# Retention units: the last unit's values by plain transposes, and the high parts of rotated queries and keys by VectorE

**Profile.** The page is one execution under the profiler, slowest core; times in us unless marked ns, Lnnn a source line. Parts: engine busy times, 40 slices in busy tenths (PEclk is TensorE's granted clock), DMA queues, the critical chain, the costliest instruction groups (busy, mean ns, idle before and its releaser), DMA issues.

```text
span 1302.8 us, 17751 instructions
## 1 busy us (share of the span) xinstructions
PE 1281.3 (98%) x6644; PEld 1087.8 (83%) x6644; DVE 957.9 (74%) x1483; ACT 604.4 (46%) x981; POOL 335.5 (26%) x247
## 2 busy tenths in 40 slices
PE   8999999999999999999999999999999999999997
PEld 7788888778898888888888878888888988888887
DVE  7776655876786768888678888778885577787663
ACT  3533222221254346667422586754462477745541
POOL 0000200055420014655434221121015312221122
PEclk9999999999999999999999999999999999999999
DMA  9946666546636620111334311223632111212211
GB/s 290 275 149 194 194 194 194 155 144 189 216 82 184 202 83 21 41 54 49 97 124 136 114 65 66 76 69 107 170 103 106 65 66 65 84 60 85 67 64 65
DMA packets 54726, 155.18 MB, mean 119 GB/s; under 512 B 7152, under 2 KB 30832, under 8 KB 44016
## 3 DMA queue, kind: packets, MB, share of 16 engines
q1 hardware_dynamic: 54640, 154.04, 38.3%
HBM read 151.92 MB, written 2.10 MB: 118 GB/s over the span
## 4 chain that ended last, share of the span: by engine, by line
PE 86%; DVE 4%; issue 3%; SPq 3%; ACT 2%; DMA 1%; POOL 1%; DVEq 0%; POOLq 0%; ACTq 0%
PE bank L1066 25%; PE bank L1068 24%; PE bank L1067 24%; SPq L971 2%; PE bank L1442 2%; PE bank L1427 1%; PE bank L1446 1%; PE bank L1315 1%; PE bank L1626 1%; PE bank L1653 1%; PE bank L1651 1%; PE bank L1415 1%; PE bank L1414 1%; PE bank L1463 1%; PE bank L1461 1%
## 5 line engine op out<-in xcount | busy, mean ns | idle before, releaser
L1066 PE MATMUL bank<-h_lo,w_hi 128*128 128x512 f32 (+1 forms) x1048 | 400.9, 383 | 1.7 <-DVE k_both L2187 0.9
L1068 PE MATMUL bank<-h_hi,w_hi 128*128 128x512 f32 (+1 forms) x1048 | 396.2, 378 | 0.0
L1067 PE MATMUL bank<-h_hi,w_lo 128*128 128x512 f32 (+1 forms) x1048 | 396.1, 378 | 0.0
L2040 DVE TENSOR_TENSOR w_lo<-w_raw,w_hi 128x2048 fp32r<-128x2048 f32 (+2 forms) x88 | 199.9, 2271 | 68.0 <-ACT w_hi L1673 67.3
L1066 PEld LDWEIGHTS bank<-h_lo,w_hi 128*128 128x128 f32 x1048 | 197.2, 188 | 39.0 <-issue 2.9
L1068 PEld LDWEIGHTS bank<-h_hi,w_hi 128*128 128x128 f32 x1048 | 197.1, 188 | 37.1
L1067 PEld LDWEIGHTS bank<-h_hi,w_lo 128*128 128x128 f32 x1048 | 197.3, 188 | 36.0 <-issue 0.5
L1673 ACT ACTIVATE w_hi<-w_raw 128x2048 fp32r<-128x2048 f32 (+2 forms) x87 | 159.4, 1832 | 85.9 <-PE bank L1068 77.9
L2068 DVE SCALAR_TENSOR_TENSOR acc<-ada_raw,cond_four,acc 128x1024 f32<-128x1024 f32 x62 | 87.7, 1415 | 3.3
L2655 DVE TENSOR_TENSOR_SCAN keep<-keep,rmats 128x127 f32<-128x127 f32 (+2 forms) x64 | 57.8, 942 | 1.0
L2795 POOL TENSOR_TENSOR beta<-beta,mats 128x256 f32<-128x256 f32 (+1 forms) x40 | 41.3, 1057 | 58.7 <-ACT beta L1989 58.7
(11 more groups left out here) (384 smaller groups left out, 2682.3 us busy)
## 6 DMA issues: line engine op xcount, KB each, us to landing
w_raw<-wt SPq DMA_DIRECT2D x78, 1024.0 KB, 5.3
ada_raw<-adat SPq DMA_DIRECT2D x256, 128.0 KB, 2.9
ada_first<-adat SPq DMA_DIRECT2D x8, 1024.0 KB, 7.8
ada_raw<-adat SPq DMA_DIRECT2D x32, 256.0 KB, 5.7
w_raw<-wt SPq DMA_DIRECT2D x8, 640.0 KB, 3.9
spare_raw<-wt SPq DMA_DIRECT2D x3, 1024.0 KB, 6.3
x<-xt SPq DMA_DIRECT2D x8, 256.0 KB, 8.0
w_raw<-wt SPq DMA_DIRECT2D x16, 128.0 KB, 4.3
```

What stands on the lines that cost most here:

```text
L1066: pe.matmul(dst, ah, bl, start=start, stop=False, skip_group_check=True)
L1067: pe.matmul(dst, al, bh, start=False, stop=False, skip_group_check=True)
L1068: return pe.matmul(dst, ah, bh, start=False, stop=stop, skip_group_check=True)
L2040: dve.tensor_tensor(w_lo[wb[T]][:, 0:n], w_raw[wb[T]][:, 0:n], f(w_hi[wb[T]][:, 0:n]), ALU.subtract).then_inc(w_lo_done, 1)
```

**Old kernel.**

- median of 3 runs: 1304.56 us (1304.34 to 1304.61)
- the profiled execution, its own time: 1304.74 us
- its span in the trace: 1302.8 us
- busy: TensorE matmul (PE): 1281.3 us, 98%
- busy: VectorE (DVE): 957.9 us, 74%
- busy: ScalarE (ACT): 604.4 us, 46%
- busy: GpSimd (POOL): 335.5 us, 26%
- TensorE's granted clock, mean: 0.998 of full speed
- ScalarE's copy of a 128x512 chunk (L1812), mean: 595 ns

**Reference program.**

```python
def hybrid_layer(x, c_act, norm_g, w_ada, b_ada, w_in, w_out, pos):
    ...
    proj = h @ w_in
    rq, rk, rv, rg, sq, sk, sv, sg = jnp.split(proj, split_at, axis=-1)
    y_ret = retention(rotary(split_heads(rq, RET_HEADS), pos),
                      rotary(split_heads(rk, RET_HEADS), pos),
                      split_heads(rv, RET_HEADS))
    y_ret = merge_heads(y_ret) * jax.nn.silu(rg)
    ...
    y = jnp.concatenate([y_ret, y_sb], axis=-1) @ w_out
    return x + gate[:, None, :] * y

def retention(q, k, v):
    ...
    o = (o_inner + o_cross).reshape(b, h, s, v.shape[-1])
    mu = jnp.mean(o, axis=-1, keepdims=True)
    var = jnp.mean(jnp.square(o - mu), axis=-1, keepdims=True)
    return (o - mu) * lax.rsqrt(var + EPS)
```

**Change tried.** GpSimd's casts of the rotated queries and keys, and of the last unit's values, are gone. VectorE makes the high part of a rotated block itself, directly behind the rotation, and waits there for the scores of the unit before. The last unit's values take the way of the other three: four plain transposes, four copies with sums by ScalarE, and on VectorE the correction by the mean, the high part and the low part.

```diff
@@ -346,8 +346,7 @@
                 steps.append(dict(op="att_scores2", l=l, u=a, g=base + a))
                 steps.append(dict(op="att_scores3", l=l, u=a, g=base + a))
             for sub, kind in enumerate(("AQ", "AK")):
-                chunk(kind, T, l=l, u=u, g=base + u, sub=sub, tmp=u >= SP_PAIRS, cast=u >= SP_PAIRS,
-                      val=u >= SP_PAIRS)
+                chunk(kind, T, l=l, u=u, g=base + u, sub=sub, tmp=u >= SP_PAIRS)
                 if sub == 0 and a == SP_PAIRS:
                     steps.append(dict(op="att_scores", l=l, u=a, g=base + a))
                 if sub == 0 and 2 <= u < SP_PAIRS:
@@ -369,7 +368,7 @@
                 steps.append(dict(op="att_out", l=l, u=a, g=base + a))
             if u == 7:
                 steps.append(dict(op="mix_split", l=l, high=range(2), low=range(4)))
-            chunk("VT", None, l=l, u=u, g=base + u, tmp=u >= SP_PAIRS, cast=u == 7)
+            chunk("VT", None, l=l, u=u, g=base + u, tmp=u >= SP_PAIRS)
             after_tile(T)
             if u == 7:
                 steps.append(dict(op="mix_split", l=l, high=range(2, 6), low=range(4, 6)))
@@ -603,7 +602,6 @@
 
         ident = mats[:, MAT["ident"]:MAT["ident"] + P]
         ones = mats[:, MAT["ones"]:MAT["ones"] + P]
-        center = mats[:, MAT["center"]:MAT["center"] + P]
         strict = mats[:, MAT["strict"]:MAT["strict"] + P]
 
         floors = rmats[:].rearrange("p a b -> p (a b)").bitcast(F32)
@@ -1323,11 +1321,7 @@
                     pe.wait_ge(chunk_taken, taken(C - 1))
                     for b in range(NB):
                         o, v = dst[:, b * P:(b + 1) * P], v_raw[:, b * P:(b + 1) * P]
-                        if d["u"] < 7:
-                            ins = pe.transpose(o, v, ident)
-                        else:
-
-                            ins = pe.matmul(o, v, center, start=True, stop=True)
+                        ins = pe.transpose(o, v, ident)
                 else:
                     order = MIX_ORDER if kind in ("OUT2", "OUT3") else range(DC)
                     for i, k in enumerate(order):
@@ -1792,7 +1786,7 @@
                     dst = qkv[:, d["n"], :]
                 elif kind == "SZ":
                     func, dst = ACT.Silu, sz[:, d["n"], :]
-                elif kind == "VT" and d["u"] < 7:
+                elif kind == "VT":
                     if d["g"] > SP_PAIRS:
                         act.wait_ge(post_done, SUMS_READ[C])
                     for b in range(NB):
@@ -2073,7 +2067,7 @@
                 for q in PIECES_WITH.get(T, ()):
                     ada_piece(q)
 
-            def rope(src, ct, sn, turned, res, half, signal):
+            def rope(src, ct, sn, turned, res, half):
 
                 for a in range(0, P, 2 * half):
                     x1, x2 = slice(a, a + half), slice(a + half, a + 2 * half)
@@ -2081,7 +2075,7 @@
                     ins = dve.tensor_tensor(turned[x2, :], src[x1, :], sn[x1, :], ALU.mult)
                 link(ins)
                 link(dve.tensor_tensor(res, src, ct, ALU.mult))
-                dve.tensor_tensor(res, res, turned, ALU.add).then_inc(signal, 1)
+                return dve.tensor_tensor(res, res, turned, ALU.add)
 
             def gain_parts(n):
 
@@ -2192,14 +2186,11 @@
                 elif kind in ("AQ", "AK"):
                     if d["u"] == SP_PAIRS:
                         dve.wait_ge(decay_in, 48)
-                    rope(t, rot_c[:], rot_s[:], rot_t[:], rot_y[:], 64, val_done)
-                    dve.wait_ge(cast_done, d["cast"] + 1)
+                    link(rope(t, rot_c[:], rot_s[:], rot_t[:], rot_y[:], 64))
+                    wait_unit_scores(dve, d["g"] - 1)
                     lo, hi = (ak_lo, ak_hi) if kind == "AK" else (aq_lo, aq_hi)
+                    link(dve.tensor_scalar(hi, rot_y[:], 1.0, None, ALU.mult))
                     ins = dve.tensor_tensor(lo, rot_y[:], f(hi), ALU.subtract)
-                elif kind == "VT" and d["u"] == 7:
-                    dve.wait_ge(cast_done, d["cast"] + 1)
-                    ins = dve.tensor_tensor(av_lo[:].rearrange("p b r -> p (b r)"), t,
-                                            f(av_hi[:].rearrange("p b r -> p (b r)")), ALU.subtract)
                 elif kind == "VT":
                     t = t.rearrange("p (b r) -> p b r", b=NB)
                     link(dve.scalar_tensor_tensor(t, v_sum[:].unsqueeze(2).broadcast_to([P, NB, P]), -1.0 / P, t,
@@ -2630,12 +2621,12 @@
                     dve.tensor_tensor(kv_lo[:], kv_f[:], f(kv_hi[:]), ALU.subtract).then_inc(qk_lo, 1)
                 elif op == "k_rope":
                     dve.wait_ge(trig_done, 2)
-                    rope(qkv[:, 3, :], cos1[:], sin1[:], rope_t[:], rope_y[:], 32, qk_val)
+                    rope(qkv[:, 3, :], cos1[:], sin1[:], rope_t[:], rope_y[:], 32).then_inc(qk_val, 1)
                     dve.wait_ge(qk_hi, 4)
                     dve.tensor_tensor(kr_lo[:], rope_y[:], f(kr_hi[:]), ALU.subtract).then_inc(qk_lo, 1)
                 elif op == "head_entry":
                     dve.wait_ge(qr_taken, 1)
-                    rope(qr_f[:], cos1[:], sin1[:], rope_t[:], rope_y[:], 32, qr_val)
+                    rope(qr_f[:], cos1[:], sin1[:], rope_t[:], rope_y[:], 32).then_inc(qr_val, 1)
                     dve.wait_ge(qn_hi_done, 1)
                     dve.tensor_tensor(qn_lo[:], bank[:, 7, :], f(qn_hi[:]), ALU.subtract).then_inc(qn_lo_done, 1)
                     rope_low(0, 0)
@@ -2796,21 +2787,9 @@
                                            ALU.mult).then_inc(seen_done, 1)
                 if op == "chunk":
                     kind, C, l = d["kind"], d["C"], d.get("l", 0)
-                    if "cast" in d and d.get("u", SP_PAIRS) >= SP_PAIRS:
-                        if "val" in d:
-                            pool.wait_ge(val_done, d["val"] + 1)
-                        else:
-                            pool.wait_ge(chunk_taken, taken(C + 1))
-                        t = tmp[:, d["m"] % 4, :]
-                        if kind == "Z":
-                            ins = cast(mixa_hi[:, d["n"], :], park[:, d["n"], :])
-                        elif kind in ("AQ", "AK"):
-                            wait_unit_scores(pool, d["g"] - 1)
-                            ins = cast(ak_hi if kind == "AK" else aq_hi, rot_y[:])
-                        elif kind == "VT":
-                            wait_unit_out(pool, d["g"] - 1)
-                            ins = cast(av_hi[:].rearrange("p b r -> p (b r)"), t)
-                        ins.then_inc(cast_done, 1)
+                    if kind == "Z":
+                        pool.wait_ge(val_done, d["val"] + 1)
+                        cast(mixa_hi[:, d["n"], :], park[:, d["n"], :]).then_inc(cast_done, 1)
                     if kind[:3] == "OUT" and not d.get("halves"):
                         pool.wait_ge(post_done, d["post"])
                         sums(d["n"], l < 2, kind == "OUT0" and d["n"] == DC - 2)
```

**Forecast.** TensorE, busy 98% of the span, was taken as the bound. Per layer, ScalarE's +0.4 us and VectorE's 1.19 us gave 1.6, 3.2 in all, queries and keys zero: 1307.7 us expected, 8 in 10 between 1306.2 and 1308.8.

**Effect.** The edit hardly moved the run time (+0.25%).

The changed kernel takes 1307.39 us (median of 7 runs, 1306.62 to 1309.6) against 1304.56 us before: a ratio of 1.0025, with a 95% interval of 1.0016 to 1.0035. The medians lie 2.8 us (0.22%) apart; the ratio stands for 3.3 us, its interval for 2.1 to 4.6. The profiled execution of the changed kernel took 1307.39 us, with a span of 1305.5 us against 1302.8. Its granted clock was 0.93 in the stretches 0 to 25 us and 725 to 750 us, where it was 1.00 before; but at the turn of the third layer's first values, behind both, the two profiles lie 0.2 us apart (765.38 and 765.58 us), so this isn't what separates them.

The account below looks back on a forecast made before the run.

Parts of the forecast that it names:

- The forecast's mechanism: Last unit, two layers: ScalarE's and VectorE's added work delays the score split and TensorE's product reading it, 1.6 us a layer.
- No slack ahead of the last product: Last unit: the split's low part ends at 1249.50 us, TensorE's product starts at 1249.55, so delays pass on.
- The sum for a layer: Last unit's values: ScalarE's +0.4 us and VectorE's 1.19 us make 1.6 us a layer, 3.2 us in all.
- ScalarE's four copies with sums: Last unit's values: four copies take 0.99 us against 0.595 for one, so VectorE's awaited casts come 0.4 us later.
- the two operations that VectorE does for the unit before: Correction and high-part copy, now also for the last unit's values, ahead of its score split: 1.19 us.
- The queries and keys: VectorE's copy replaces GpSimd's cast; values come earlier, but VectorE has slack (idle 4.38 us before the last stage): zero.
- strongest case for the other side: Query and key copies' 0.6 us savings open unseen TensorE waits, delay partly hidden: 1304.0 us; chance within 0.2%: 0.2.
- The plain transposes: Last unit's turn of values: they spare TensorE a few tenths just ahead of the product, only lengthening its wait.

**Why the prediction was right.**

The main cause of the slower kernel is that VectorE comes later to the split of the last unit's scores, for which TensorE waits: it has two operations more ahead of it, 1.18 us, and waits 0.55 us longer for ScalarE, whose copies of the values take longer. From the turn of the last unit's values to the product that uses them it is 11.50 us in place of 9.85 in both layers, and TensorE's wait for the split's low part is 2.2 us each time. With the values' part of the change alone the product starts just as late (11.49 and 11.50 us); with the queries' and keys' part alone it starts as before, and the kernel takes 1303.84 us against 1304.07.

- **The end was forecast as slower, 1307.7 us; it was 1307.39.** In a second timing, on another occasion, the changed kernel took 1309.77 us against 1303.98, above the range of 1306.2 to 1308.8. The forecast's mechanism holds for both, with the same 11.50 us and 2.18 us; but it has no term for the clock (below), so that the median came so close is in part luck.
- **No slack ahead of the last product.** The forecast read it from the end of the score split's low part and the start of the product, 0.05 us apart. That was right: with 1.21 us of subtractions moved from ahead of the split to behind it, the product started 1.20 us earlier, and TensorE's wait there fell from 2.18 to 0.98 us. Not all of it was kept: TensorE then waited for work that came later, and the stretch up to the next layer took 0.4 us more.
- **The sum for a layer, 1.6 us, was 1.65.** It was put together from ScalarE's four copies with sums (+0.4 us) and the two operations that VectorE does for the unit before (1.19 us from start to start). VectorE's part came out as read, 1.18 us. ScalarE's was sized too small: the forecast took 0.99 us from start to start for four copies less 0.595, the busy time of one; from start to start one copy is 0.48 us and the four are 1.00, and VectorE's wait for the next casts grew by 0.55. About 0.1 us comes off because GpSimd's cast no longer runs beside VectorE's subtractions. The two errors nearly cancel, so the close sum is in part luck. With only the high part moved to VectorE, the product came 0.37 us later, so by subtraction most of the loss is the correction and the copies with sums; these two were not tried apart.
- **The queries and keys were counted as zero.** That step was off by half a microsecond, in the change's favour. VectorE had slack in the last unit, as the forecast said; but in the first retention unit of the third layer TensorE waited 0.26 us for it, and there the earlier copies won 0.54 us, once. The forecast had put such a gain into its strongest case for the other side, as a wait that the trace does not show; the trace of the kernel before does show it. Two layers at 1.65 us less 0.54 make 2.8 us; the two profiled spans lie 2.7 us apart, the medians 2.8.
- **The plain transposes gain nothing.** The last unit's turn cost 0.44 us in place of 0.89, ahead of a wait. TensorE only waits longer, as forecast.
- **Not forecast: falls of the clock behind the long wait.** In two of three profiled executions with waits of 2.18 us (the values' part alone, and the changed kernel timed again) the granted clock fell to 0.5 right behind the one in the third layer, and the layer took 1.5 us more. Behind the waits of 1.0 us or less in the same place it did not fall, in five profiles. The mean granted clock of every run says how common falls are. In the eight profiles a mean of 0.997 or 0.998 goes with no fall ahead of the end, and one of 0.996 or less with at least one. Of the runs with the 2.18 us waits 2 of 17 reached 0.997, of those of the other kernels timed beside them 62 of 89. So falls are far more common in the kernels with the long waits, and most of their executions cost more than the waits. That the wait itself brings the fall is not shown: a mean doesn't say where the clock fell, and in the first profile of the changed kernel it fell in the first and second layers, not behind the wait. The two runs at 0.998 took 1306.62 us (the changed kernel) and 1306.68 (its values' part alone), against 1303.27 to 1304.60 for the kernel before at 0.998; there the 2.8 us of the waits are about the whole difference.

In the changed kernel the low part of the last scores starts at 1250.50 us, behind work that it doesn't need, and it comes 1.2 us earlier when the program puts it ahead of two subtractions. The Trainium skill's page "TensorE: Matmul & The Clock Gate", in its section "Architectural detail: the array is 16× 32×32, not 1× 128×128", says that ScalarE and VectorE take their instructions strictly in order. The trace agrees.

**What to carry to other kernels.**

Where an engine works in program order, price an operation by what stands behind it and not by its engine's load: VectorE was 74% busy and idle for 6.6 us just ahead, and still the two operations put ahead of the last split, 1.18 us, delayed TensorE by their full length. Cheaper work on the busiest engine was worth nothing ahead of a wait: the turn's 0.45 us went into it. Before a part of a change is counted as zero, go through the list of the busiest engine's waits in all its stages, since one short wait of 0.3 us there was worth half a microsecond.

**What the runs showed of the hardware.**

A stretch behind a wait of TensorE can cost more than the wait. Three profiles (two of the changed kernel, one with its values' part alone) have a wait of 2.18 us in the third layer and in the fourth. Two of these six were followed by a fall from 2.4 to 1.2 GHz (granted clock 0.50), with TensorE idle right ahead of it, and the stretch up to the next layer took 269.6 us in place of 268.1. The wait in the fourth layer was not followed by one in any of the three. A fall needs no wait: in the changed kernel's first profile one came near 726 us, with TensorE at work without a gap, on matmuls of 256 columns and, between them, seven groups of four with one to three columns.

GpSimd and VectorE disturb each other unevenly. In the kernel before, one of VectorE's subtractions beside GpSimd's cast took 783 ns, and without the cast none took over 693. These are the views of their line (durations are least, median, most), first in the kernel before and then with that one cast moved to VectorE:

```profile
L2735 DVE TENSOR_TENSOR h_lo<-mixf,h_hi x5: 677/679/783, 1241.7 to 1245.1; 128x512 fp32r<-128x512 f32 x5
```

```profile
L2736 DVE TENSOR_TENSOR h_lo<-mixf,h_hi x4: 684/686/693, 1242.4 to 1245.2; 128x512 fp32r<-128x512 f32 x4
```

In the kernel before, a copy by VectorE that began beside a multiplication of GpSimd took 1.40 us, against 0.43 alone:

```profile
887.12 1.40 DVE L2208 TENSOR_SCALAR av_hi<-tmp 128x512 fp32r<-128x512 f32 x1
```

```profile
886.44 1.79 POOL L2820 TENSOR_TENSOR mixf<-o_sum,ag 128x512 f32<-128x512 f32 x1 [2.13 <-DVE o_sum L2710]
```

The Trainium skill's page "SBUF — State Buffer", section "Who interferes with whom", says that the two share a pair of ports as an exclusive lock and that the later one waits until the other is through. The copy agrees, as it ends at 888.52 us, 0.3 behind GpSimd's multiplication. For a VectorE instruction with two inputs in SBUF beside one of GpSimd that reads SBUF, the same page of the Trainium skill says the same in its "Summary: rules for kernel authors". There the trace differs: three such subtractions ran in part or whole beside a cast of 1.59 us (1242.10 to 1243.69), and only one was longer, by 0.1 us.
